# Two score pairs inside V's last chunk, output projections tile by tile at their end, the last item's places later, and the small vectors issued by ScalarE

## The diff under test

- `load_bias` moves from ScalarE's queue to SyncE's: the first four loads behind the weights of the second output projection, the later ones each after the maxima that free their buffers, with the second half of the first expert slots behind them.
- The scores, maxima and exponentials of the first two pairs of the odd attention are placed between the two halves of V's last chunk, which now uses bank 7 in place of bank 3.
- Both output projections do their last chunk tile by tile (both halves of a tile in a row). In the first one the transposes of the two latent norms stand between tiles; residuals and norms on VectorE and ScalarE are ordered tile by tile. Splits of the first output projection's slots stand earlier in the attention's tail.
- `put` is made, turned and copied inside the last item, not ahead of the first one.
- The twelve small vectors are issued by ScalarE, so that x, ctx and the weights follow the constants in SyncE's queue.

The helpers `exps`, `maxima` and `scores` hold the code that stood in the attention loops.

```diff
@@ -52,7 +52,7 @@
-ODD_BANKS = [(0, 1, 2, 7), (0, 1, 2, 7), (3, 4, 5, 6), (0, 1, 2, 7), (3, 4, 5, 6), (0, 1, 2, 7)]
+ODD_BANKS = [(0, 1, 2, 7), (0, 1, 2, 7), (3, 4, 5, 6), (0, 1, 2, 7), (3, 4, 5, 6), (7, 4, 5, 6)]
@@ -380,28 +380,27 @@
+        def exps(act, s, plan, p, at):
...
-        def attention_act(act, s, plan, p, pt, mod_copy, split_to, load_bias, gate):
+        def attention_act(act, s, plan, p, pt, mod_copy, split_to, gate, first=0):
...
-                    if not plan["even"] and at + 2 < pairs:
-                        load_bias(2 * at + 4)
-                        load_bias(2 * at + 5)
+                if first <= at < pairs:
+                    exps(act, s, plan, p, at)
@@ -412,8 +411,8 @@
                     gate()
-                if plan["even"] and at == pairs + 2:
-                    split_to(WOUT0_S + 2)
+                if plan["even"] and at in (pairs - 1, pairs, pairs + 3):
+                    split_to(WOUT0_S + min(at - pairs + 1, 2))
@@ -421,13 +420,6 @@
             sp.dma_start(const[:], a["constants"]).then_inc(const_loaded, 16)
-            for layer, rows in (("e", vrow0), ("o", vrow1)):
-                sp.dma_start(rows[0:48, :], a[f"{layer}_b_mod"].rearrange("o (r p) -> (o r) p", p=P)).then_inc(vec_loaded, 16)
...
-            sp.dma_start(vrow0[88:96, :], a["c_ctx"].rearrange("(r p) -> r p", p=P)).then_inc(vec_loaded, 16)
             sp.dma_start(x_lat[:], a["x"].rearrange("o (t p) d -> p (o t) d", p=P)).then_inc(x_loaded, 16)
@@ -509,13 +501,12 @@
-            def gate_up_slots(s, turns, e, c):
+            def gate_up_slots(s, turns, e, c, part=(0, 1, 2, 3)):
...
@@ -533,7 +524,26 @@
-            gate_up_slots(MOE_S, 0, 0, 0)
+            def load_bias(u):
+                t, h = u // HEADS_O, u % HEADS_O
+                for r2 in range(2):
+                    row = 2 * t + r2
+                    src = bass.AP(bias_dram.tensor, (h * ROW_SHIFTS + ROWS - 1 - row) * GRID_W * P + GRID_W - 1,
+                                  [[P - 1, GRID_W], [GRID_W * P, ROWS], [1, GRID_W]])
+                    sp.dma_start(o_bias[r2 * GRID_W:(r2 + 1) * GRID_W, u % 4, :].rearrange("p (k c) -> p k c", c=GRID_W),
+                                 src).then_inc(bias_landed[u % 4], 16)
+            sp.wait_ge(bias["wrote"], 16)
+            sp.wait_ge(norms[3]["lo"], TILES)
+            for u in range(4):
+                load_bias(u)
+            gate_up_slots(MOE_S, 0, 0, 0, (0, 1))
+            for u in range(4, 2 * HEADS_O):
+                if u % 2 == 0:
+                    sp.wait_ge(attns[1]["nm"], u // 2 - 1)
+                load_bias(u)
+            gate_up_slots(MOE_S, 0, 0, 0, (2, 3))
             with sp.Fori(0, EXPERTS - 2) as i:
@@ -737,6 +737,13 @@
+            for layer, rows in (("e", vrow0), ("o", vrow1)):
+                act.dma_start(rows[0:48, :], a[f"{layer}_b_mod"].rearrange("o (r p) -> (o r) p", p=P)).then_inc(vec_loaded, 16)
...
@@ -779,20 +786,23 @@
             mod_copy(1, 7)
-            attention_act(act, attns[0], even_plan, qkv_p, qkv_pt, mod_copy, split_to, load_bias,
+            attention_act(act, attns[0], even_plan, qkv_p, qkv_pt, mod_copy, split_to,
                           lambda: gate(gates[0], f_gate, (0, 1), (2, 0)))
...
             load_table(ACT.Sqrt)
-            split_to(WOUT0_S + 5)
+            split_to(WOUT0_S + 4)
             def mixed_roots(i0, i1):
...
-            mixed_roots(0, LAT_TILES)
-            norm_roots(norms[1], (0, 1), x_ready=(resids[0]["x"], 0))
+            for i in range(LAT_TILES):
+                mixed_roots(i, i + 1)
+                norm_roots(norms[1], (i,), i, (resids[0]["x"], i))
+            norm_hi(norms[1], (0,), f_mod)
+            split_to(WOUT0_S + 5)
+            norm_hi(norms[1], (1,), f_mod, 1)
             mixed_roots(LAT_TILES, TILES)
-            norm_hi(norms[1], (0, 1), f_mod)
@@ -811,11 +821,14 @@
             resid_roots(resids[2], 2, lambda i: used(WIN1_S - 1), lambda i: bank_pair(3 + 2 * i))
-            split_to(WIN1_S + 2)
+            split_to(WIN1_S + 3)
             norm_roots(norms[3], (2, 3), 2, (resids[2]["x"], 0))
...
                 split_to(WIN1_S + 2 * n + 3)
+                if n == 5:
+                    for at in range(2):
+                        exps(act, attns[1], odd_plan, o_p, at)
                 for b in range(2):
@@ -828,19 +841,16 @@
                     norm_hi(norms[3], (2, 3), f_mod, 2)
-                if n == 3:
-                    act.wait_ge(bias["wrote"], 16)
-                    act.wait_ge(norms[3]["lo"], TILES)
-                    for u in range(4):
-                        load_bias(u)
                 split_to(WIN1_S + 2 * n + 4)
-            attention_act(act, attns[1], odd_plan, o_p, o_pt, mod_copy, split_to, load_bias,
-                          lambda: gate(gates[3], m_gate, (0,), (2,)))
+            attention_act(act, attns[1], odd_plan, o_p, o_pt, mod_copy, split_to,
+                          lambda: gate(gates[3], m_gate, (0,), (2,)), 2)
             load_table(ACT.Sqrt)
-            split_to(MOE_S + 1)
-            resid_roots(resids[3], 2, lambda i: (mixed, TILES + i) if i < LAT_TILES - 1 else used(WOUT1_S + 3), lambda i: bank_pair(2 * i))
+            split_to(MOE_S)
             for i in range(2):
+                resid_roots(resids[3], i + 1, lambda i: (mixed, TILES + i) if i < LAT_TILES - 1 else used(WOUT1_S + 3),
+                            lambda i: bank_pair(2 * i), i)
+                if i:
+                    split_to(MOE_S + 1)
                 act.wait_ge(resids[3]["x"], i + 1)
@@ -885,21 +895,22 @@
             silu_chunk(MOE_S + 1, 0, 0)
-            act.wait_ge(router["turned"], 2)
-            act.activation(put_t[:].rearrange("p t n -> p (t n)"), ps[:, 6, 0:2 * P], ACT.Copy).then_inc(router["copied"], 1)
             act.wait_ge(route_ready, 1)
...
-            def item_steps(i):
+            def item_steps(i, places=False):
                 for c in range(1, CHUNKS_O):
                     step(i * CHUNKS_O + c - 1, i if c == 1 else None)
+                    if places and c == 3:
+                        act.wait_ge(router["turned"], 2)
+                        act.activation(put_t[:].rearrange("p t n -> p (t n)"), ps[:, 6, 0:2 * P], ACT.Copy).then_inc(router["copied"], 1)
...
                 step(i * CHUNKS_O + CHUNKS_O - 1)
-            item_steps(last)
+            item_steps(last, True)
             end = last * CHUNKS_O + CHUNKS_O - 1
@@ -1045,27 +1056,30 @@
+            def maxima(s, plan, at):
...
+            def attention(s, plan, p, pt, first=0):
...
+                    if first <= at < pairs:
+                        maxima(s, plan, at)
@@ -1181,15 +1195,18 @@
             coefficients(1, 1)
+            split_to(WOUT0_S + 4)
+            scale, modulate, split = norm_parts(norms[1], (0, 1), 0, 1, f_tmp, f_mod, (0, 2))
+            resid(resids[0], (0,), ((gates[0]["sb"], 1),), lambda i: bank_pair(2 * i), f_gate, f_tmp)
+            scale(0)
+            resid(resids[0], (1,), ((gates[0]["sb"], 1),), lambda i: bank_pair(2 * i), f_gate, f_tmp, 1)
+            dve.wait_ge(st["coef0"], 4)
+            modulate(0)
+            scale(1)
+            split(0)
+            modulate(1)
             split_to(WOUT0_S + 5)
-            resid(resids[0], (0, 1), ((gates[0]["sb"], 1),), lambda i: bank_pair(2 * i), f_gate, f_tmp)
-            dve.wait_ge(st["coef0"], 4)
-            scale, modulate, split = norm_parts(norms[1], (0, 1), 0, 1, f_tmp, f_mod, (0, 2))
-            scale(0)
-            scale(1)
-            for i in range(2):
-                modulate(i)
-                split(i)
+            split(1)
             resid(resids[0], (2, 3), (None, (gates[0]["sb"], 2)), lambda i: bank_pair(2 * i), f_gate, f_tmp, 2)
@@ -1199,11 +1216,14 @@
             resid(resids[2], (2, 3), (None, (gates[2]["sb"], 1)), lambda i: bank_pair(3 + 2 * i), f_gate, f_tmp)
-            split_to(WIN1_S + 2)
+            split_to(WIN1_S + 3)
             scales, modulates = norm_ffn(norms[3], (2, 3), 1, 0, 2)
...
                 split_to(WIN1_S + 2 * n + 3)
+                if n == 5:
+                    for at in range(2):
+                        maxima(attns[1], odd_plan, at)
                 for b in range(2, 4):
@@ -1217,17 +1237,29 @@
                 split_to(WIN1_S + 2 * n + 4)
-            attention(attns[1], odd_plan, o_p, o_pt)
-            split_to(MOE_S + 1)
-            resid(resids[3], (0, 1), ((gates[3]["sb"], 1),), lambda i: bank_pair(2 * i), m_gate, m_tmp)
-            dve.wait_ge(h_norm["spread"], 2)
-            for i in range(2):
+            attention(attns[1], odd_plan, o_p, o_pt, 2)
+            split_to(MOE_S)
+            def resid_row(i):
+                resid(resids[3], (i,), ((gates[3]["sb"], 1),), lambda i: bank_pair(2 * i), m_gate, m_tmp, i)
+            def scaled_row(i):
                 dve.wait_ge(h_norm["root"], i + 1)
...
```

(149 more changed lines are left out.)

50 lines of the change are left out of this document (6 added, 44 removed).

## The computation

```python
def sandwich_layer(x, ctx, ...):                      # once for each layer
    y_lat, y_ctx = mixer(modulate(x, g_pre_mix, ...), modulate(ctx, g_pre_mix, ...))
    x = x + m_lat[2] * rms_norm(y_lat, g_post_mix)
    x = x + m_lat[5] * rms_norm(ffn(modulate(x, g_pre_ffn, ...)), g_post_ffn)
    ...                                               # the same for ctx in layer 0
# m_lat, m_ctx = silu(c) @ w_mod + b_mod, silu(c_ctx) @ w_mod + b_mod, cut in six
# layer 0: mixer = attention of 8 global and 8 windowed heads (with sink), ffn = SwiGLU, D_FF 2816
# layer 1: mixer = 16 heads, scores of latent keys + a learned 2-D relative bias, all context keys;
#          ffn = top-2-of-8 mixture of SwiGLU experts, D_FF_EXPERT 3584
```

## Where the time went without the edit

| | us |
|---|---|
| median of 3 runs | 1949.58 (1945.59 to 1951.35) |
| profiled execution, its own time | 1948.32 |
| profiled execution, span in the trace | 1946.6 |
| TensorE (PE) busy | 1841.3, 95% of the span |
| VectorE (DVE) busy | 1342.5, 69% |
| ScalarE (ACT) busy | 1098.5, 56% |
| GpSimd (POOL) busy | 83.6, 4% |

### Its profile

How to read it: one execution, slowest core, us unless ns; L and a number is a source line. 1 busy time by engine, 2 the same in 40 slices (tenths; PEclk the granted TensorE clock), 3 DMA queues, 4 the chain that set the end, 5 groups by cost and what they waited for, 6 DMA issues and landing times.

```text
span 1946.6 us, 25802 instructions
## 1 busy us (share of the span) xinstructions
PE 1841.3 (95%) x9288; PEld 1467.2 (75%) x9288; DVE 1342.5 (69%) x1131; ACT 1098.5 (56%) x1037; POOL 83.6 (4%) x113
## 2 busy tenths in 40 slices
PE   4999988999999999977889999999999999999997
PEld 2856567788778888746768888888888888888885
DVE  3466536544654563264578888888888888888896
ACT  3234534434443352244467777777777777777774
POOL 2010003100000000021100000000000000000100
PEclk8999999999999999989899999999999999999999
DMA  9355877956455543331489999999999999999994
GB/s 351 137 220 217 316 202 237 342 186 193 153 191 178 193 152 128 99 76 29 156 308 378 371 384 361 395 375 374 383 365 387 373 376 382 363 391 363 379 394 154
DMA packets 261794, 535.83 MB, mean 275 GB/s; under 512 B 34177, under 2 KB 79409, under 8 KB 261729
## 3 DMA queue, kind: packets, MB, share of 16 engines
q1 hardware_dynamic: 236144, 502.85, 72.2%
q0 software_dynamic: 8176, 27.91, 4.2%
q10 hardware_dynamic: 17408, 4.20, 1.1%
HBM read 511.82 MB, written 23.07 MB: 275 GB/s over the span
## 4 chain that ended last, share of the span: by engine, by line
PE 88%; DVE 5%; ACT 3%; issue 2%; DMA 1%; ACTq 0%; SPq 0%; DVEq 0%
PE ps L1397 26%; PE ps L1399 25%; PE ps L1398 25%; PE ps L1589 2%; PE ps L1608 2%; PE ps L1415 2%; PE ps L1568 1%; PE ps L1835 1%; DVE wlo L924 1%; ACT whi L640 1%; DMA raw<-in_e_w_mod 1%; DVE neg_max L1061 1%; PE ps L1623 1%; DVE f_mod L977 1%; PE ps L1573 1%
## 5 line engine op out<-in xcount | busy, mean ns | idle before, releaser
L924 DVE TENSOR_TENSOR wlo<-raw,whi 128x2048 fp32r<-128x2048 f32 x428 | 979.0, 2292 | 319.1 <-ACT whi L640 318.7
L640 ACT ACTIVATE whi<-raw 128x2048 fp32r<-128x2048 f32 x428 | 819.4, 1918 | 387.4 <-PE ps L1399 377.2
L1397 PE MATMUL ps<-whi,hh 128*128 128x512 f32 x1504 | 597.6, 397 | 20.6 <-DVE wlo L924 6.1
L1399 PE MATMUL ps<-wlo,hh 128*128 128x512 f32 x1504 | 589.5, 392 | 0.0
L1398 PE MATMUL ps<-whi,hl 128*128 128x512 f32 x1504 | 589.1, 392 | 0.0
L1397 PEld LDWEIGHTS ps<-whi,hh 128*128 128x128 f32 x1504 | 285.0, 189 | 79.5 <-issue 14.2
L1399 PEld LDWEIGHTS ps<-wlo,hh 128*128 128x128 f32 x1504 | 284.7, 189 | 60.7
L1398 PEld LDWEIGHTS ps<-whi,hl 128*128 128x128 f32 x1504 | 285.4, 190 | 57.1
L1397 PE MATMUL ps<-whi,m_hth 128*128 128x512 f32 x448 | 178.1, 398 | 1.9 <-DVE m_htl L1333 1.9
L1399 PE MATMUL ps<-wlo,m_hth 128*128 128x512 f32 x448 | 178.1, 398 | 0.0
L1398 PE MATMUL ps<-whi,m_htl 128*128 128x512 f32 x448 | 178.0, 397 | 0.0
(11 more groups left out here) (236 smaller groups left out, 1492.0 us busy)
## 6 DMA issues: line engine op xcount, KB each, us to landing
raw<-in_o_w_gate SPq DMA_DIRECT2D x224, 512.0 KB, 5.4
raw<-in_o_w_up SPq DMA_DIRECT2D x224, 512.0 KB, 5.9
raw<-in_o_w_down SPq DMA_DIRECT2D x224, 512.0 KB, 5.3
raw<-in_e_w_mod SPq DMA_DIRECT2D x48, 512.0 KB, 9.0
raw<-in_o_w_mod SPq DMA_DIRECT2D x48, 512.0 KB, 6.2
raw<-in_e_w_gate SPq DMA_DIRECT2D x44, 512.0 KB, 4.0
raw<-in_e_w_up SPq DMA_DIRECT2D x44, 512.0 KB, 5.0
raw<-in_e_w_down SPq DMA_DIRECT2D x44, 512.0 KB, 4.3
```

The lines of the kernel that those rows point to most:

```text
L640: act.activation(whi[:, n % SPLIT, :], raw[:, s % RAW, :], ACT.Copy).then_inc(hi_ready, 1)
L924: dve.tensor_tensor(wlo[:, n % SPLIT, :], raw[:, s % RAW, :], whi[:, n % SPLIT, :].bitcast(F32), ALU.subtract).then_inc(lo_ready, 1)
L1397: pe.matmul(out, lh, rh, start=start, stop=False)
L1399: return pe.matmul(out, lh, rl, start=False, stop=stop)
```

## Expected

TensorE was taken to bound the kernel, each closed gap coming off the end. Terms 12 + 6 + 4 + 2.5 + 6 + 1.5 + 3 gave 35 us, taken as 32 for shared gaps: 1918 us, range 1907 to 1934.

## Measured

The kernel now needs 1.0% less time.

| | before | after |
|---|---|---|
| median, us | 1947.85 (4 runs, 1945.59 to 1951.35) | 1928.01 (4 runs, 1926.37 to 1931.15) |
| profiled execution, its own time | 1948.32 | 1928.64 |
| span in the trace | 1946.6 | 1926.9 |

The ratio is 0.9899, 95% interval 0.9886 to 0.9912: 19.8 us faster, where 32 us had been forecast, counted from the 1949.6 us of the three runs known then; 1928.01 us lies inside the range of 1907 to 1934.

The account below looks back on a forecast made before the run.

Parts of the forecast that it names:

- Bias transfers off ScalarE: Odd attention: issuing bias transfers from SyncE brings a pair from about 5.2 to 4.3 us; 14 pairs give 12 us.
- The next bound: Odd attention: with ScalarE relieved, pairs are limited next by the bias loop over two pairs of buffers, at 4.3 us.
- First scores inside V's last chunk: Start of odd attention: two pairs' scores inside V's last chunk remove most of the first stall and the copy before it, 6 us.
- The first output projection tile by tile: First output projection: both latent norms finish under it; 3.9 us waiting for hl and 2 us of half clock go, 6 us.
- Earlier splits in the even attention's tail: Wait for f_gate, 5.3 us: earlier splits remove 2.5 us, the rest going to a longer attention tail.
- Vectors off SyncE: Kernel start: without twelve vector transfers ahead, the stream of modulation weights TensorE waits for starts 4 us sooner.
- The second output projection tile by tile: Second output projection: tile order gives only 1.5 us, as the router's chain follows the last tile anyhow.
- The late `put`: Before the first expert split: ScalarE is freed there, so 3 us of a 5.4 us wait should go.
- The way to slower: Odd attention: bias transfers queued with weights land late, each of 14 pairs takes 2.8 us more, 1966 us; slower 0.03.

## Afterwards

### Why the prediction was right in its direction and its gain too high by twelve

The change took 19.8 us off, 1947.85 to 1928.01 us; the forecast was a gain of 32, from 1949.6 to 1918. The direction and the closed gaps were foreseen; some 5 of the 19.8 us were not, 2.0 at the passage to the odd layer and 2.7 that TensorE's clock gave around the first output projection. **The main cause is three closed gaps of TensorE**: the first output projection tile by tile (4.7 us slower with the old order put back alone), the scores of two pairs inside V's last chunk (5.3 us slower with them put back behind it), and the bias transfers issued by SyncE (3.3 us slower with ScalarE issuing them again). In each of these runs the trace shows the same gap open again; the 3.3 us by itself lies within the intervals. Three further steps, the vectors, the second output projection and the late `put`, gave nothing. Most of the missing 12 us lies in the size given to the bias move, in the vectors and in the place of the late `put`.

- **Bias transfers off ScalarE: forecast 12 us, measured 3.3 by the medians and 6.9 in the pairs' own time between the two kernels; the term that was mis-sized.** The step took 5.2 us a pair, the whole stage over its pairs, to come down to 4.3. But 25 of the stage's 85 us lie outside the intervals from the third to the sixteenth pair: the first stall, which had a term of its own, and the tail. These 13 intervals took 4.6 us each before and take 4.1 now. Nor were they alike: from the 3rd to the 8th pair they already ran at 4.1 us each, and only the last eight came down, from 5.0 to 4.2. The next bound, the loop of the bias over two pairs of buffers, was named rightly: maxima, transfers of 0.6 us issue each, 3.5 us to landing, mask, add, maxima again, 8.3 us for two pairs. With ScalarE issuing again, the last eight took 38.5 us instead of 33.3, 3.2 of these 5.2 us at a lower clock (granted 0.91 against 1.00), and a faster clock in the tail hid 2.8 of them.
- **First scores inside V's last chunk: forecast 6, measured 5.3.** From V's last product to the third pair's scores 8.65 us became 1.43. Of the 7.2 us, 2.0 are the two pairs' scores, which TensorE now does inside V's chunk; the 5.2 us of waiting are the gain.
- **The first output projection tile by tile: forecast 6, measured 4.7 by the medians and 6.4 in the stage's own time.** TensorE's 3.9 us wait for `hl`, the low part of the norm's result, is gone, and the stage runs at full clock to the next gates, as stated.
- **Earlier splits in the even attention's tail: forecast 2.5, seen at most 1.4, and not as stated.** The attention's tail grew by 3.0 us, as the splits went in between, and the wait before the projection shrank by 3.2, so nothing came off there. With the tile order put back alone, 2.7 us of the stage's gain stayed, all of it clock: 1.4 us in the projection, which starts at full clock behind the shorter wait, and 1.3 us behind a wait that was 3.9 us in both kernels. This part was not undone by itself, so what the splits did for the clock is not shown.
- **Vectors off SyncE: forecast 4, measured nothing (1.4 us faster when put back, within the intervals).** The step said that the weight stream would start 4 us sooner and that TensorE waits for it. It did start sooner, but it did not end sooner: the last modulation weights were waited for until 34.4 us before and 34.3 us after, because they are issued only when TensorE has used a buffer, at 24.9 us before and 26.1 after, behind the first norm. The vectors, issued beside x and the weights, reached TensorE at 14.20 us instead of 9.15, and the norm of x, behind them in ScalarE's order, began at 15.33 us instead of 13.88. The Trainium skill, page "DMA: Bandwidth & Descriptors", section "Issuing engines are not separate DMA queues", says that transfers begun by different engines share the same 16 DMA engines and interleave; the later landing agrees with it.
- **The second output projection tile by tile: forecast 1.5, seen nothing.** Its first product and the second transposition of `h_row`, the router's input rows, moved by 21.06 and 20.87 us. VectorE's order puts both residuals ahead of the first `h_row`, so the chain behind the last tile is as long as it was. Not undone by itself.
- **The late `put`, the last item's places made, turned and copied inside that item: forecast a gain of 3, nothing gained.** It does save 4.7 us ahead of the first expert's second chunk. But the step asked only what leaves the front and not what the new place would stop. The copy stands in ScalarE's in-order queue ahead of splits that TensorE needs, and waits 7.07 us for a transpose that TensorE reaches only at the end of its step; that chunk took 24.06 us instead of 17.6. With the places ahead of the first item again the kernel took 1925.37 us, 2.6 less and within the intervals; in the traces the 4.6 us gained up to the second turn of `m_h` (the transposition of an expert's hidden values, once in each chunk) are lost again behind it. With only the copy moved behind the next step's copy of `m_h` it took 1921.03 us, 7.0 us below the changed kernel, of which its trace shows 4.3 where the copy acts.
- **The way to slower, bias transfers that land late in one queue with the weights, did not happen:** they landed 2.4 us (median) after their issue from either engine.

The three parts and the two without gain, as measured one by one, give 3.3 + 5.3 + 4.7 - 2.6 - 1.4 = 9.3 us, not 19.8: the single undoings are each uncertain by two to three us, parts can do each other's work, and TensorE's clock moves stages by as much (from the first product of the input projection to that of the first output projection seven traces with the same code there have 215.2 to 217.8 us). The marks of the two traces account for all of it. Up to the first output projection 0.7 us were lost, and there 9.1 gained. At the passage to the odd layer, where the change splits one weight slot more ahead of the norm and the forecast had no term, 2.0 were gained: a wait of 2.8 us became one of 2.0, and the granted clock rose from 0.96 to 0.98; this was not undone by itself. The two pairs' scores inside V cost 2.1. From V's end to the second projection 12.8 were gained, 7.2 of them ahead of the third pair and 6.9 in the pairs, with 1.3 lost in the tail to a lower clock (0.83 against 0.91). Up to the first expert product 2.2 were lost, mostly in the router's matmuls at half clock, 5.9 gained up to the second turn of `m_h`, 6.6 lost up to the 54th, in the last item, and 1.5 gained behind it, at a granted clock of 0.95 against 0.92.

### What to carry to other kernels

Where one engine prepares data several slots ahead of another, a copy that waits for that other engine's *current* step drains the whole lead: put it where the preparing engine already waits for the same step. Before a per-item saving is multiplied by the number of items, take the stage's beginning and end off and read the period in each part of it; items that already run at the next bound have nothing to give. Before a stream is started sooner, look at what frees the buffers of its last transfers. A transfer moved to another issuing engine saves that engine's issue time, not transfer time, and small transfers can land later when they are issued beside large ones.

### What the runs showed of the hardware

- TensorE's granted clock differed between runs of nearly the same instructions. In the tail of the odd attention the same 2.99 us wait was followed by half clock (1.2 GHz: 1.94 us for eight transposes) in the changed kernel and by full clock (2.4 GHz: 1.07 us) with the bias issued by ScalarE. The router's 32 matmuls on `m_silu` took 3.84 us before and 5.47 us after, where the granted clock of the router's stretch was 0.84 and 0.77. Such places move a stage by one to three us, as much as several of the terms in question.
- ScalarE and SyncE take the same time to issue one 64 KB bias transfer, 0.64 and 0.62 us (median), and both see it land 2.4 us later (median). The Trainium skill, in the same section of "DMA: Bandwidth & Descriptors", says that issuing from several engines at once saves only the sequencer's time; the equal landing times agree. It calls that time usually small beside the transfer; here it was a quarter of it, four times in each pair.
- The experts' steps are periodic: from the second step up to the last item each took 16.96 or 16.97 us in both traces, and 17.83 or 17.84 once in each item. One stalled step of 24.06 us stands out against that at once, where the totals by line hardly show it.
